# The first mixer's output product: a feature block is a head, and six waits elsewhere are moved

**Profile.** One profiled execution on the slowest core, in us unless ns is written; L12 is line 12 of the kernel. 1 busy time (PEld: TensorE's weight loads), 2 busy tenths in 40 slices (PEclk: granted clock), 3 DMA queues, 4 the chain that ended last, 5 costly groups with the idle time before them and its releaser, 6 DMA issues.

```text
span 2350.9 us, 29628 instructions
## 1 busy us (share of the span) xinstructions
PE 2288.5 (97%) x11229; PEld 1143.2 (49%) x11429; DVE 1347.7 (57%) x2765; ACT 915.8 (39%) x1095; POOL 1178.3 (50%) x558
## 2 busy tenths in 40 slices
PE   8999999999999999999999999999999999999998
PEld 4556444444444564544566444444444444444443
DVE  3668474554425545898896555555555544555555
ACT  3233342333333443111687333344444334444432
POOL 1002346655543347410000676666666666888873
PEclk9999999999999999999999999999999999999999
DMA  6031358989752239834588886666666666776641
GB/s 220 0 108 37 142 168 247 259 238 262 226 156 72 72 126 261 223 117 157 206 323 311 286 244 201 197 197 192 192 194 189 193 170 176 200 203 172 173 113 45
DMA packets 404136, 427.16 MB, mean 182 GB/s; under 512 B 276258, under 2 KB 343078, under 8 KB 392500
## 3 DMA queue, kind: packets, MB, share of 16 engines
q1 hardware_dynamic: 397684, 414.05, 58.3%
q10 hardware_dynamic: 6336, 11.54, 1.3%
HBM read 286.06 MB, written 72.37 MB: 152 GB/s over the span
## 4 chain that ended last, share of the span: by engine, by line
PE 56%; DMA 2%; POOL 1%; ACT 1%; issue 1%; DVE 1%; SPq 1%; POOLq 0%; ACTq 0%; DVEq 0%
PE ps L1860 27%; PE ps L2168 23%; PE ps L2207 3%; DMA gate_matrix<-split 1%; PE ps L2184 1%; PE ps L2185 1%; DMA ring<-in_peer_v 1%; SPq L691 1%; PE ps L2133 1%; ACT split L1382 1%; POOL u_split L955 0%; POOL split L836 0%; PE ps L2073 0%; DMA arena<-u_split 0%; POOL u_split L841 0%
## 5 line engine op out<-in xcount | busy, mean ns | idle before, releaser
L1860 PE MATMUL ps<-split,arena 128*128 128x512 bf16 x3712 | 819.7, 380 | 5.8 <-DVE consts L2940 1.6
L1860 PEld LDWEIGHTS ps<-split,arena 128*128 128x128 bf16 x3792 | 371.1, 98 | 449.5 <-issue 4.3
L2168 PE MATMUL ps<-arena 128*128 128x512 bf16 x1886 | 415.7, 379 | 2.1 <-DMA arena<-u_split 0.3
L961 POOL TENSOR_TENSOR split<-ring,split 128x1024 bf16<-128x1024 f32 x140 | 299.3, 2146 | 76.4 <-ACT split L1417 76.4
L836 POOL TENSOR_TENSOR split<-ring,split 128x4096 bf16<-128x4096 f32 x26 | 207.2, 7971 | 197.1 <-ACT split L1189 194.7
L1860 PE MATMUL ps<-arena,split 128*128 128x512 bf16 x1316 | 296.8, 381 | 5.0 <-DVE arena L2640 2.0
L2168 PEld LDWEIGHTS ps<-arena 128*128 128x128 bf16 x1920 | 187.7, 98 | 227.2 <-DMA arena<-u_split 0.8
L955 POOL TENSOR_TENSOR u_split<-ring,u_split 128x1024 bf16<-128x1024 f32 x80 | 167.7, 2127 | 191.1 <-ACT u_split L1404 191.1
L947 POOL TENSOR_TENSOR split<-ring,split 128x1024 bf16<-128x1024 f32 x44 | 92.7, 2138 | 258.1 <-ACT split L1414 258.1
L1860 PEld LDWEIGHTS ps<-arena,split 128*128 128x128 bf16 x1344 | 142.9, 107 | 150.0 <-DVE arena L2640 6.1
L1417 ACT ACTIVATE split<-ring 128x1024 bf16<-128x1024 f32 x140 | 146.3, 1054 | 172.2 <-POOL ring L971 66.6
(11 more groups left out here) (357 smaller groups left out, 3125.1 us busy)
## 6 DMA issues: line engine op xcount, KB each, us to landing
ring<-in_peer_v SPq DMA_DIRECT2D x32, 2048.0 KB, 8.3
ring<-in_peer_u SPq DMA_DIRECT2D x20, 2048.0 KB, 12.0
ring<-in_w_ff SPq DMA_DIRECT2D x16, 2048.0 KB, 8.2
gate_matrix<-split SPq DMA_DIRECT2D x16, 2048.0 KB, 7.5
arena<-gate_matrix SPq DMA_DIRECT2D x32, 1024.0 KB, 6.8
arena<-in_peer_u SPq DMA_DIRECT2D x48, 512.0 KB, 4.8
turned_table<-u_split SPq DMA_DIRECT2D x48, 512.0 KB, 5.6
ring<-turned_table SPq DMA_DIRECT2D x12, 2048.0 KB, 9.1
```

Source lines behind the costliest of these rows:

```text
L961: pool.tensor_tensor(part_place(i, 1), block, part_place(i, 0), ALU.subtract).then_inc(v_lo, 1)
L1860: mm = pe.matmul(dst, a(k), b(k), start=n == 0, stop=n == len(terms) - 1)
L2168: mm = pe.matmul(up_bank(j), a, b, start=n == 0, stop=n == len(terms) - 1)
```

**Starting point.**

- median of 3 runs: 2349.71 us (2343.17 to 2353.16)
- the profiled execution: 2352.68 us, span 2350.9 us
- TensorE (PE) busy: 2288.5 us, 97% of the span
- VectorE (DVE) busy: 1347.7 us, 57%
- ScalarE (ACT) busy: 915.8 us, 39%
- GpSimd (POOL) busy: 1178.3 us, 50%
- granted TensorE clock: 0.992 of full

**Reference program.**

```python
def first_block(x, ...):
        h = rms_norm(x, g_mix_norm[l])
        z = h @ w_in[l]
        ...
        y_a = mlstm_group(q_m, k_m, v_m, o_m, gates, b_gates[l], g_mlstm_out[l])   # (B,S,512), four heads of 128
        y_b = mla_group(c_q, c_kv, k_pe, cos, sin, g_cq[l], g_ckv[l], w_uq[l], w_ukv[l], g_q[l], g_k[l])
        x = x + jnp.concatenate([y_a, y_b], axis=-1) @ w_out[l]
        h = rms_norm(x, g_ffn_norm[l])
        x = x + jnp.square(jax.nn.relu(h @ w_ff1[l])) @ w_ff2[l]
    return x
# second block
    x = x + jnp.concatenate([ret_out, diff_out], axis=-1) @ w_out[l]
    x = x + peer(rmsnorm(x, norm_ffn_g[l]), peer_wq[l], peer_subkeys[l], peer_u[l], peer_v[l])
    return rmsnorm(x, final_norm_g)
```

**Patch.**

`w_out` is loaded so that a feature block is one head's 128 features in order, and the gains are loaded to match (four small transfers in place of one). The blocks are turned one at a time, in the order of `Y1_BLOCKS`, between the last attention tiles, and the first four token tiles of the product run side by side in four banks, block by block. The high half of the first weight chunk is made in four pieces during the heads; the output gate's sigmoid in two. In the feed-forward layer the square is written into the PSUM bank it comes from, and TensorE waits for `ff_lo` in place of `ff_relu` before it fills that bank again. In the second block `mixed_probs` of the last tile, two sums of squares' roots on GpSimd and one square on ScalarE come earlier in their engine's order.

```diff
+        y1T = [[part(arena, at + 256 * half, T, dt=BF16) for at in (13344, 13856, 14368, 8208, 8720, 9232, 9744, 15200)] for half in range(2)]
+        Y1_BLOCKS = (0, 1, 4, 5, 2, 6, 3, 7)
+        OUT_BANKS = (2, 3, 0, 1, 2, 3, 2, 3)
...
-            w_out = ins["w_out"][0].rearrange("(p k) n -> p k n", k=KD)
+            w_out = ins["w_out"][0].rearrange("(k p) n -> p k n", k=KD)
...  GpSimd
+            mlstm_rms(2)
             pool.wait_ge(w_hi, 1)
             for q in range(4):
...
             first_low.then_inc(w_lo, 1)
-            mlstm_rms(2)
             mlstm_rms(3)
...
                 if s == 18:
                     inverse_rms(1, D, 33, 0)
+                    inverse_rms(1, D, 34, 1)
                 split_low(s, s % 4)
                 if s == 18:
-                    inverse_rms(1, D, 34, 1)
+                    inverse_rms(1, D, 35, 2)
                 for b in range(2):
                     pre_low(2 * (s - 3) + b, b)
-                    if s == 18 and b == 0:
-                        inverse_rms(1, D, 35, 2)
...
+            inverse_rms(1, D, 69, 0)
             split_low(27, 3)
-            inverse_rms(1, D, 69, 0)
...  ScalarE
+            def y1_high(n):
+
+                b = Y1_BLOCKS[n]
+                act.wait_ge(turned, TURN["out"] + n + 1)
+                act.activation(y1T[0][n], bank(4 + n % 2), ACT.Copy, scale=gains[:, G_Y1 + b:G_Y1 + b + 1]).then_inc(turned_hi, 1)
...
+                if h >= 2:
+                    out_high(0, slice(1024 * (2 * h - 3), 1024 * (2 * h - 2)), h == H - 1)
...
                 act.wait_ge(head_out, h + 1)
+                if h == H - 1:
+                    y1_high(0)
+                    y1_high(1)
...
-                if h == 2:
-                    out_high(0)
+                if 1 <= h < H - 1:
+                    out_high(0, slice(2048 * (h - 1), 2048 * (h - 1) + 1024), False)
+            for n in range(2, KD):
+                y1_high(n)
             squares.wait()
             out_high(1)
...
+            mix2_squares(1)
             pre_high(15, 0)
-            mix2_squares(1)
...  TensorE
+            def turn_y1(first, last):
+
+                for n in range(first, last):
+                    b = Y1_BLOCKS[n]
+                    pe.wait_ge(y_ready if b < H else att_norm, NT * (b % H + 1))
+                    if n >= 2:
+                        pe.wait_ge(turned_lo, TURN_LO["out"] + n - 1)
+                    turn(b, 4 + n % 2, lambda t: y1[:, t, b * P:(b + 1) * P])
+
+            def out_products(tiles, blocks):
+
+                c = tiles[0] // 4
+                wh, wl = high((S_OUT + c) % 2, KD), low((S_OUT + c) % 2, KD)
+                for n in tiles:
+                    rows_ = slice(n % 4 * P, (n % 4 + 1) * P)
+                    for b in blocks:
+                        if n == 0:
+                            pe.wait_ge(turned_lo, TURN_LO["out"] + b + 1)
+                        for i, (half, w) in enumerate(((0, wh), (0, wl), (1, wh))):
+                            mm = pe.matmul(bank(OUT_BANKS[n]), y1T[half][b][:, rows_], w[:, Y1_BLOCKS[b], :],
+                                           start=b == 0 and i == 0, stop=b == KD - 1 and i == 2)
+                    if blocks[-1] == KD - 1:
+                        mm.then_inc(mm_done, 1)
...
                 attend(4 * h + 2)
+                if h == H - 1:
+                    pe.wait_ge(head_read, H)
+                    turn_y1(0, 2)
                 attend(4 * h + 3)
             attend_turn(H * NT - 1)
             attend_value(H * NT - 2)
+            turn_y1(2, 4)
+            pe.wait_ge(w_hi, S_OUT + 1)
+            pe.wait_ge(w_lo, S_OUT + 1)
+            out_products(range(3), (0, 1))
             attend_value(H * NT - 1)
+            turn_y1(4, 6)
+            out_products(range(3), (2, 3))
+            turn_y1(6, 8)
+            out_products(range(3), (4, 5))
+            out_products((3,), range(6))
+            out_products(range(4), (6,))
+            out_products(range(4), (7,))
...
+            out_products((6,), range(KD))
...
-            turn_features("out", y1)
-            for c in range(2):
-                linear_chunk(S_OUT + c, MM["out"] + 4 * c, False, turning=None if c else "out", turned_next=c == 1)
+            row_turns("ffn", xn_spread, NT, 0)
+            pe.wait_ge(mm_out, MM["out"] + 6)
+            out_products((7,), range(KD))
...  feed-forward, TensorE
-                    pe.wait_ge(ff_relu, 4 * g + max(j - 1, 0))
+                    pe.wait_ge(ff_lo, 4 * g + max(j - 1, 0))
...  feed-forward, VectorE
-                    dve.tensor_tensor(hid[:, j % 2, :], relu[:, j % 2, :], relu[:, j % 2, :], ALU.mult).then_inc(ff_sq, 1)
+                    dve.scalar_tensor_tensor(bank(2 + j % 2), bank(2 + j % 2), 0.0, relu[:, j % 2, :], ALU.max, ALU.mult).then_inc(ff_sq, 1)
...
-                    dve.tensor_tensor(hid_lo[:, par, j, :], hid[:, j % 2, :], hid_hi[:, par, j, :], ALU.subtract).then_inc(ff_lo, 1)
+                    dve.tensor_tensor(hid_lo[:, par, j, :], bank(2 + j % 2), hid_hi[:, par, j, :], ALU.subtract).then_inc(ff_lo, 1)
...  second mixer, VectorE
             for i in range(H * NT + 3):
+                if i == H * NT:
+                    mixed_probs(i - 1)
...
                 if i == H * NT:
-                    mixed_probs(i - 1)
                     decayed_scores(0)
```

More of the change, by code:

```diff
@@ L242, in build @@
         relu = part(arena, 8192, 2, T)
-        hid = part(arena, 9216, 2, T)
         hid_hi = part(arena, 10240, 2, 4, T, dt=BF16)
@@ L514, in gate_banks @@
             return ps[:, 2 * (k % 2):2 * (k % 2) + 2, :].rearrange("p b (t n) -> p (b t) n", t=4)
-        SMALLS = 25
+        SMALLS = 28
         block = ctx.enter_context(nc.Block())
@@ L540, in _ @@
                     for at, name, parts, cols in (
-                        (G_Y1, "g_mlstm_out", (0, 64), KD), (G_FFN, "g_ffn_norm", (0, P), KD),
+                        (G_FFN, "g_ffn_norm", (0, P), KD),
                         (G_MIX2, "norm_mix_g_2", (0, P), KD),
@@ L546, in _ @@
                                       ins[name][0].rearrange("(p k) -> p k", k=cols)).then_inc(small_in, 16)
+                    for h in range(H):
+                        sp.dma_start(gains[:, G_Y1 + h:G_Y1 + h + 1],
+                                      ins["g_mlstm_out"][0, h * P:(h + 1) * P].rearrange("(p k) -> p k", k=1)).then_inc(small_in, 16)
                     sp.dma_start(gains[:, G_QN:G_QN + 1], ins["g_q"][0, 0:P].rearrange("(p k) -> p k", k=1)).then_inc(small_in, 16)
@@ L1118, in _ @@
                         row_exp(i)
+                if t == 3:
+                    act.wait_ge(mm_out, 15)
+                    act.activation(o1[:, 0:3, :], o1[:, 0:3, :], ACT.Sigmoid).then_inc(o_sig, 1)
                 nope_rows(t)
@@ L1122, in _ @@
             act.wait_ge(mm_out, 16)
-            act.activation(o1, o1, ACT.Sigmoid).then_inc(o_sig, 1)
+            act.activation(o1[:, 3, :], o1[:, 3, :], ACT.Sigmoid).then_inc(o_sig, 1)
             def attend_exp(i):
@@ L1131, in attend_exp, with out_high @@
                                accum_out=row_sum[:, i:i + 1]).then_inc(att_exp, 1)
-            def out_high(c):
+            def out_high(c, part=slice(0, 4096), last=True):
                 act.wait_ge(ring_in[1 + c], arrived(1 + c, 1))
-                act.activation(split[:, c, 0, :], ring[:, 1 + c, :], ACT.Copy).then_inc(w_hi, 1)
+                step = act.activation(split[:, c, 0, part], ring[:, 1 + c, part], ACT.Copy)
+                if last:
+                    step.then_inc(w_hi, 1)
+            def y1_high(n):
+                b = Y1_BLOCKS[n]
+                act.wait_ge(turned, TURN["out"] + n + 1)
+                act.activation(y1T[0][n], bank(4 + n % 2), ACT.Copy, scale=gains[:, G_Y1 + b:G_Y1 + b + 1]).then_inc(turned_hi, 1)
             for h in range(H):
@@ L1196, in turned_high @@
                     act.activation(hi[:, k, :], bank(turn_bank(stage, k)), ACT.Copy, scale=gains[:, gain + k:gain + k + 1]).then_inc(turned_hi, 1)
-            turned_high("out", G_Y1)
             split_high(2, 2, 1)
@@ L1819, in _ @@
             attend_value(H * NT - 2)
+            turn_y1(2, 4)
+            pe.wait_ge(w_hi, S_OUT + 1)
+            pe.wait_ge(w_lo, S_OUT + 1)
+            out_products(range(3), (0, 1))
             attend_value(H * NT - 1)
[L1822 to L1832, removed]
+            turn_y1(4, 6)
[5 more added lines that the diff above has]
+            out_products(range(4), (7,))
+            pe.wait_ge(w_hi, S_OUT + 2)
+            pe.wait_ge(w_lo, S_OUT + 2)
+            pe.wait_ge(mm_out, MM["out"] + 1)
+            out_products((4,), range(KD))
+            pe.wait_ge(mm_out, MM["out"] + 2)
+            out_products((5,), range(KD))
+            pe.wait_ge(mm_out, MM["out"] + 5)
+            out_products((6,), range(KD))
             xn_rows = xn.rearrange("p t (k c) -> p t c k", k=KD)
@@ L1861, in three_pass, with linear_chunk @@
                 return mm
```

(18 more changed lines are left out.)

**Effect.** Change in run time: +0.22%.

The changed kernel takes 2353.88 us (median of 20 runs, 2348.04 to 2357.52), the kernel before 2348.47 us (20 runs): a ratio of 1.0022, 95% interval 1.0016 to 1.0028, so 5.4 us slower. The forecast was 2344.5 us, faster, with a range of 2335 to 2353 us. The execution of before whose trace was read above, with 2352.68 us, was one of that kernel's longer ones, so that the traced execution of the changed kernel, with a span of 2351.6 us, is only 0.7 us longer; stages are compared here, not spans.

What follows compares the result with a forecast made beforehand. TensorE was taken to bound the kernel, so only its idle or waiting time could be won. Terms 3 + 1 + 0 - 0.3 + 1.5, about 5 us: 2349.7 to 2344.5 us, range 2335 to 2353 us.

Steps and rivals of the forecast that it cites:

- the feed-forward term nets about zero: Feed-forward layer: reading PSUM wins most of TensorE's 2.0 us waits; the stricter low-half wait costs about 1.4 us.
- strongest way to the other side: Feed-forward: TensorE stops for ScalarE's late square in eight groups, 16 us, giving about 2361 us; over 0.5% slower 0.07.
- VectorE freed from GpSimd: Feed-forward square took 7.43 us under a GpSimd split; reading PSUM wins most of TensorE's 2.0 us wait.
- the gain ahead of the output product: First attention to its output product: 3 us from filling TensorE's waits, about 1 us from quartering the weight's high half.
- the seam: First attention to its output product: transposes and first 18-matmul groups fill waits, winning 3 of 4.1 us idle.
- the weight's high half in four pieces: Window from 220 us, idle 1.7 us while ScalarE makes the high half in one piece: quartering wins about 1 us.
- GpSimd would now split nearer the last head: First attention's end: GpSimd's split of the weight's low half comes nearer the last head; named as a counterweight, no size.
- the row scaling is blocked all the same: Reordered sums of squares: VectorE's row scaling is blocked by GpSimd's 8 us split; plus 0.4 us, minus 0.7 us.
- The 0.7 us lost in the output product: One of two stages with reordered sums: row scaling blocked by GpSimd's 8 us split, minus 0.7 us.
- The last probabilities: TensorE's wait on the last tile's probabilities: making them earlier wins about 1.5 of 1.8 us.

**Why the prediction was wrong.**

**The main cause.** The changed kernel is 5.4 us slower because its feed-forward layer became 15.8 us longer (345.12 us for 329.31), which is more than all it won elsewhere. With the feed-forward part alone put back the kernel took 2338.88 us, 0.9967 of the kernel before, against 2353.88 us with it; the feed-forward part alone on the kernel before made it 2359.38 us, against 2346.91 us of the kernel before in the same series. Squaring in PSUM keeps the PSUM bank of a block in use until the low half is subtracted, and the subtraction needs ScalarE's square. ScalarE's square of each group's first block stands behind two casts that wait for a transfer, so it comes 4.6 to 6.0 us late in six of the eight groups, and TensorE, which now needs that bank for the group's third block, stops 1.6 to 3.0 us in each of the six, plus 2.25 us where one up-product follows another directly: 14.2 us of waits, and 3.4 us more in slower matmuls behind the two longest, where the granted clock is 0.83. With ScalarE's first square moved ahead of those casts, and nothing else changed, the six waits were gone and the kernel took 2340.19 us.

**The step that failed: "the feed-forward term nets about zero".** The layer measured +15.8 us. The forecast set 2.0 us of old waits to win against 1.4 us more at the one place where up-products touch. Both sizes came out: the old waits went, and TensorE waited 2.25 us at that place in place of 0.79, though 1.7 us of slower matmuls behind this wait were not in the forecast. (The 2.0 us are TensorE's waits on the rectified half, L2640, which VectorE makes ahead of the square, not on the square itself; the next block's rectification stands behind the square in VectorE's order.) The error was to price the new wait with VectorE's own square and subtraction alone, 1.4 us, and to leave ScalarE's square out of the sum. In the kernel before ScalarE was just as late. There, in the third of the eight groups, the block was rectified by 375.5 us, and the cast ahead of ScalarE's square (L1210) ended at 380.8 us (379.74 + 1.06):

```profile
369.40 21.01 PE L1860 MATMUL ps<-arena,split 128*128 128x512 bf16 x94
...
374.78 0.69 DVE L2640 TENSOR_SCALAR arena<-ps 128x512 f32<-128x512 f32 x1 [4.49 <-PE ps L1860]
...
379.74 1.06 ACT L1217 ACTIVATE u_split<-arena 128x1024 bf16<-128x1024 f32 x1 [3.53 <-DMA arena<-in_peer_u]
380.71 0.61 ACT L1210 ACTIVATE arena<-arena 128x512 bf16<-128x512 f32 x1
```

The up-product ran through all the same, because TensorE asked only for the rectified half, which VectorE makes without ScalarE. The forecast did name this as its strongest way to the other side: TensorE stopping for ScalarE's square behind its transfer, about 2 us in each of eight groups and 16 us in all. The mechanism is the one that came; that its 16 us meet the 15.8 us of the layer is partly luck, as six groups stopped and not eight, 11.9 us in all, and the rest is the wait where up-products touch and the slower matmuls. The way was left out of the sum, and slower by over 0.5% was given 0.07. The measured 0.2% lies within 0.5%, which was given 0.69, because what was won elsewhere set off most of the layer's loss. The size was there to be read: in the kernel before, in those six groups, the two casts ahead of ScalarE's first square waited 31.6 us for transfers, 5.0 to 5.7 us a group.

**Half right: VectorE freed from GpSimd.** The forecast held that a square read from PSUM would no longer be held up by GpSimd. It was not (0.70 us beside an 8 us split, where it took up to 7.43 us), and VectorE was busy 69.3 us less in the layer (182.84 to 113.53). Little of that was on the path: TensorE had waited 2.0 us for it in all.

**Too small, and in the wrong places: the gain ahead of the output product.** Forecast were 4 us, 3 at the seam between the first attention and its output product and 1 for the weight's high half in four pieces. From the first attention tile's scores to the row turn behind the output product's last tile the changed kernel is 6.5 us shorter (155.09 to 297.07 before, 153.88 to 289.34 after, 142.0 to 135.5 us), but in other places than the forecast said, so that its total came near by luck:

- The output gate's sigmoid, which the forecast left out, won 4.9 us by the third tile.
- The high half in four pieces won 3.1 us by the fifteenth tile, not 1: the 1.59 us wait went, and with it 1.5 us of slower matmuls behind it. This too is read from the traces; no run has it alone.
- The seam, for which 3 us were forecast, lost 1.5 us: from the fifteenth tile's scores to the same end it takes 62.47 us in place of 60.95 (226.87 to 289.34, 236.12 to 297.07). Four of its waits, 3.1 us, fell to 0.2 us, much as forecast, but a fifth grew from 1.21 to 4.39 us.

The grown wait, 4.39 us, is for ScalarE's last exponential, and slower matmuls follow it (transposes 1.91 for 1.04 us; granted clock 0.74 from 240 to 250 us). TensorE, GpSimd, VectorE and ScalarE there, from the timeline of the changed kernel:

```profile
225.86 8.44 POOL L834 TENSOR_TENSOR split<-ring,split 128x1024 bf16<-128x1024 f32 x4 [6.60 <-ACT split L1144]
...
232.34 1.98 DVE L2648 SCALAR_TENSOR_TENSOR small<-small 128x8 f32<-128x8 f32 x1
...
236.83 0.68 DVE L2538 TENSOR_REDUCE small<-ps 128x1 f32<-128x512 f32 x1
236.95 1.26 ACT L1152 ACTIVATE arena<-ps,gains 128x512 bf16<-128x512 f32 x2 [5.39 <-DVE arena L2659]
...
238.84 0.67 ACT L1138 ACTIVATE ring<-ps,small 128x512 f32<-128x512 f32 x1
...
239.66 1.11 PE L1804 MATMUL ps<-consts,ring 128*128 128x128 f32 x4 [4.39 <-ACT ring L1138]
```

The forecast said that GpSimd would now split nearer the last head, and gave that no price. The split ran from 226 to 234 us in both kernels; the last head came 8.5 us earlier and met it. VectorE's small step there took 1.98 us, 0.17 us before, until GpSimd's split ended, so the last tile's row maximum came late; and ScalarE made two turned blocks (1.26 us) ahead of the exponential. That these two make the wait is read from the trace; another order of either was not tried.

**Right: the row scaling is blocked all the same.** The forecast said that the earlier roots of two sums of squares, on GpSimd, would only put VectorE's row scaling behind GpSimd's 8 us split, for 0.4 us won in the second mixer's norm and 0.7 us lost in its output product. In the second mixer's norm it took 5.02 us, in its output product 5.29 us, 0.75 us when free:

```profile
640.00 7.95 POOL L841 TENSOR_TENSOR split<-ring,split 128x4096 bf16<-128x4096 f32 x1
...
643.48 5.02 DVE L2695 TENSOR_SCALAR arena<-x_sb,small 128x1024 f32<-128x1024 f32 x1
```

TensorE's two waits in the norm are 3.13 and 3.23 us, 3.68 and 3.22 before: 0.5 us won. The Trainium skill (SBUF — State Buffer, section "SBUF: two separate sides") says that VectorE, in an operation with two SBUF inputs or in a mode that takes both ports, and GpSimd hold one pair of ports in turn for a whole instruction; this trace agrees, with the 5.02 us above, and with the squared block, one of whose operands lies in PSUM, at 0.70 us under the same kind of split.

The 0.7 us lost in the output product did not come: the wait of 2.51 us ahead of its first row was none in the changed kernel, but also none with the feed-forward part alone on the kernel before and 0.40 us with the sigmoid's two pieces alone, where that place is unchanged, so it cannot be credited to the reordering. The last probabilities won 1.1 us (1.75 to 0.69 us) for the 1.5 forecast.

**The sum.** Traces: first mixer -6.5, feed-forward layer +15.8, last probabilities -1.1, which is +8.2 us; the medians say +5.4, the two traced spans only +0.7. Most of what remains lies in two stretches that vary between executions of the same code. From the first norm turn to the second mixer's first product it is 18.7 us in the changed kernel, but 21.4 us with the feed-forward part put back, whose code there is the same, and 21.2 us in the kernel before. From the first turn of the expert layer's keys to its first key scores it is 36.7 us in the changed kernel (878.10 to 914.80), 40.8 us in the traced execution of the kernel before (873.59 to 914.38) and 37.0 us in that kernel with the sigmoid's two pieces alone (868.59 to 905.58).

**What to carry to other kernels.**

A wait that moves to a later step of a chain takes on every engine of that chain: before a PSUM bank is held for one step more, look at when each input of that step arrives in the trace, the other engine's place in its own program order above all, and not at the step's duration alone. An operand moved to PSUM to escape GpSimd can be right for VectorE and wrong for TensorE; here the placement cost 13 to 15 us until one 0.6 us operation of ScalarE in each group was put ahead of two casts that wait for a transfer. When idle time at a seam is counted as winnable, count also what runs into the engine that will set the pace next.

**What was not expected of the hardware.**

A short stop can cost more than itself: behind a 2.29 us wait at the second attention tile a score product of two matmuls took 1.94 us where it takes 1.12 us, and the granted clock of those 10 us was 0.66; in the feed-forward layer waits of 2.25 and 3.04 us had 1.7 us of slower matmuls behind them, waits of 1.60 to 2.03 us had none; but in the first mixer of the kernel before a wait of 1.59 us had them too (a value product of eight matmuls at 1.92 us for 1.06, granted clock 0.86 from 230 to 240 us). A VectorE step on 128 x 8 elements is held by GpSimd like a large one: 1.98 us for 0.17 us.
